# Expert layer: scatter of a tile's output queued two tiles behind the gather instead of four, and down weights loaded with rows dealt over the partitions

## The diff under test

Three edits. The down weights (rows of 4 KB) are loaded so that partition p of a slab gets rows p and 128 + p instead of two neighbouring rows; gate and up weights keep neighbouring rows. The transposes of the hidden rows take 128 neighbouring columns each, to match. In GpSimd's list, gather m is followed by scatter m-2 instead of scatter m-4, so two scatters instead of four follow the last gather.

```diff
@@ expert (SyncE)
                 half = w[0, bass.ds(e, 1), j * rows_:(j + 1) * rows_, :]
-                return half.rearrange("a (p k) n -> p (a k) n", p=P)
+                if w.shape[-1] == F:
+                    return half.rearrange("a (p k) n -> p (a k) n", p=P)
+                return half.rearrange("a (k p) n -> p (a k) n", p=P)
@@ GpSimd
             for m in range(2, NE):
                 gather(m)
-                if m >= 4:
-                    scatter(m - 4, e_row[:, m - 4:m - 3])
-            for m in range(NE - 4, NE):
-                scatter(m, e_row[:, m:m + 1])
+                scatter(m - 2, e_row[:, m - 2:m - 1])
+            scatter(NE - 2, e_row[:, NE - 2:NE - 1])
+            scatter(NE - 1, e_row[:, NE - 1:NE])
@@ turn_hid (TensorE)
                 for k in range(4):
-                    last_ = T.transpose(p6[:, k * P:(k + 1) * P], e_hid.rearrange("t (h p k) -> t h k p", h=2, k=2)[:, k // 2, k % 2, :], ident)
+                    last_ = T.transpose(p6[:, k * P:(k + 1) * P], e_hid[:, k * P:(k + 1) * P], ident)
                 last_.then_inc(hid_turned, 1)
```

## The computation

```python
hid = silu(ragged_dot(xs, w_gate, sizes)) * ragged_dot(xs, w_up, sizes)
ys = ragged_dot(hid, w_down, sizes) * ws[:, None]
out = zeros_like(t).at[tok].add(ys)      # xs = t[tok], rows sorted by expert
```

## Baseline

| | |
|---|---|
| median of three runs | 1365.69 us (1364.45 to 1367.44) |
| profiled execution: time, span | 1365.69 us, 1363.8 us |
| TensorE busy | 1246.7 us (91%) |
| VectorE busy | 877.4 us (64%) |
| ScalarE busy | 712.1 us (52%) |
| GpSimd busy | 195.4 us (14%) |
| DMA traffic | 316.19 MB, mean 232 GB/s |

### Profiler output for the unedited kernel

One profiled execution on the slowest core, in us unless ns is written; L12 is line 12 of the kernel. 1 busy time (PEld: TensorE's weight loads), 2 busy tenths in 40 slices (PEclk: granted clock), 3 DMA queues, 4 the chain that ended last, 5 costly groups with the idle time before them and its releaser, 6 DMA issues.

```text
span 1363.8 us, 17952 instructions
## 1 busy us (share of the span) xinstructions
PE 1246.7 (91%) x6113; PEld 1027.5 (75%) x6113; DVE 877.4 (64%) x1001; ACT 712.1 (52%) x833; POOL 195.4 (14%) x211
## 2 busy tenths in 40 slices
PE   6999999999999999999818999999999999999970
PEld 5878777788887878788716888878877877777860
DVE  5445445577434444465545998878888888888843
ACT  4444333433333333232225777777777777777732
POOL 3200000000000000003340222212111111111114
PEclk9999999999999999999958999999999999999985
DMA  9251112345334242543545999999999999999916
GB/s 318 99 187 51 55 69 85 132 157 176 116 105 143 93 173 87 210 169 127 208 156 205 371 377 374 371 360 357 369 361 363 370 358 352 369 364 365 362 56 255
DMA packets 78319, 316.19 MB, mean 232 GB/s; under 512 B 12624, under 2 KB 13824, under 8 KB 53664
## 3 DMA queue, kind: packets, MB, share of 16 engines
q1 hardware_dynamic: 67232, 295.28, 58.5%
q0 software_dynamic: 10720, 19.82, 5.6%
q10 hardware_dynamic: 288, 0.07, 0.0%
HBM read 282.32 MB, written 49.56 MB: 243 GB/s over the span
## 4 chain that ended last, share of the span: by engine, by line
PE 90%; issue 3%; DMA 2%; POOLq 1%; POOL 1%; ACT 1%; DVE 1%; DVEq 0%; ACTq 0%; SPq 0%
PE pA L441 26%; PE pA L443 25%; PE pA L442 25%; PE pX L1688 2%; PE pA L1507 2%; PE pX L1523 2%; PE p L1703 1%; PE p L1514 1%; PE p L1598 1%; PE pX L1589 1%; PE p L1635 1%; DMA raw<-in_w_in_dram 1%; DMA xgt<-h_d,xgt 1%; PE p L1629 1%; POOLq L805 1%
## 5 line engine op out<-in xcount | busy, mean ns | idle before, releaser
L441 PE MATMUL pA<-whi,sth 128*128 128x512 f32 (+1 forms) x1152 | 469.0, 407 | 33.8 <-issue 23.9
L443 PE MATMUL pA<-whi,stl 128*128 128x512 f32 (+1 forms) x1152 | 447.4, 388 | 0.0
L442 PE MATMUL pA<-wlo,sth 128*128 128x512 f32 (+1 forms) x1152 | 445.3, 387 | 0.0
L429 DVE TENSOR_TENSOR wlo<-raw,whi 128x2048 fp32r<-128x2048 f32 x120 | 272.8, 2287 | 41.7 <-ACT whi L422 35.5
L441 PEld LDWEIGHTS pA<-whi,sth 128*128 128x128 f32 x1152 | 219.2, 190 | 88.0 <-issue 45.7
L429 DVE TENSOR_TENSOR wlo<-arena,whi 128x2048 fp32r<-128x2048 f32 x95 | 217.0, 2288 | 63.8 <-ACT whi L422 61.1
L442 PEld LDWEIGHTS pA<-wlo,sth 128*128 128x128 f32 x1152 | 219.3, 190 | 44.4 <-issue 5.7
L422 ACT ACTIVATE whi<-raw 128x2048 fp32r<-128x2048 f32 x120 | 229.4, 1917 | 44.8 <-DMA raw<-in_expert_w_down_dram 29.7
L443 PEld LDWEIGHTS pA<-whi,stl 128*128 128x128 f32 x1152 | 218.3, 189 | 45.7
L422 ACT ACTIVATE whi<-arena 128x2048 fp32r<-128x2048 f32 x95 | 182.6, 1922 | 70.1 <-DMA arena<-in_expert_w_up_dram 46.7
L441 PE MATMUL pA<-whi,bth 128*128 128x512 f32 x384 | 154.1, 401 | 7.5 <-DVE btl L1361 5.6
(11 more groups left out here) (187 smaller groups left out, 1104.9 us busy)
## 6 DMA issues: line engine op xcount, KB each, us to landing
arena<-in_expert_w_gate_dram SPq DMA_DIRECT2D x62, 1024.0 KB, 14.1
raw<-in_expert_w_down_dram SPq DMA_DIRECT2D x62, 1024.0 KB, 14.1
raw<-in_expert_w_up_dram SPq DMA_DIRECT2D x33, 1024.0 KB, 13.5
arena<-in_expert_w_up_dram SPq DMA_DIRECT2D x31, 1024.0 KB, 14.0
raw<-in_w_in_dram SPq DMA_DIRECT2D x15, 1024.0 KB, 8.0
arena<-in_x_dram SPq DMA_DIRECT2D x8, 512.0 KB, 4.0
z_d<-arena SPq DMA_DIRECT2D x8, 512.0 KB, 2.7
arena<-ao_d SPq DMA_DIRECT2D x16, 256.0 KB, 2.7
```

What stands on the lines that cost most here:

```text
L429: nc.vector.tensor_sub(wlo[:, base % SPLIT_SLOTS, :], raw_slots[slot], whi[:, base % SPLIT_SLOTS, :].bitcast(F32)).then_inc(lo_conv, 1)
L441: nc.tensor.matmul(out_ap, hi[:, k, :], wh, start=first, stop=False)
L442: nc.tensor.matmul(out_ap, hi[:, k, :], wl, start=False, stop=False)
L443: return nc.tensor.matmul(out_ap, lo[:, k, :], wh, start=False, stop=last)
```

## Measured

New time over old: 1.0622, so slower.

| | before | after |
|---|---|---|
| median | 1366.37 us (1364.45 to 1367.44) | 1451.43 us (1446.36 to 1455.41) |
| ratio, 95% interval | | 1.0622 (1.0582 to 1.0662) |
| profiled execution: time, span | 1365.69 us, 1363.8 us | 1457.19 us, 1455.4 us |
| TensorE busy | 1246.7 us (91%) | 1276.7 us (88%) |
| turn of tile 2 to turn of tile 31, for each of 29 steps | 18.63 us | 21.73 us |

The change makes the kernel 6.2% slower. Up to the expert loop the two executions run alike (the turn of tile 1 is at 735.73 us before and at 733.42 us after), and the 29 steps account for 29 x 3.10 = 90 us of the 91.6 us between the spans. (The profiled execution of the changed kernel was 6 us slower than its median.)

A forecast was written before the change was run, and what follows sets the result against it. TensorE bounds the expert loop, DMA queues close behind. Steps of 17.7 us plus 2.5 late plus 1.6 clock give about 21.8, 3.3 over today; 29 steps add 95 to 1366: 1461, shaded to 1450 us, range 1385 to 1520.

The forecast's parts named there:

- The deadline: Expert loop: 7.1 us from the gather's earliest start to the turn; landings 4.0 to 13.1 us; turn taken 2.5 us late.
- an undisturbed step: Expert loop: a step without late slabs, 17.7 us, against 18.51 us each over thirty steps before the change.
- its sum of 1461 us: Whole kernel: 1366 us plus 95 us for 29 longer steps, shaded to 1450 us for gathers that land sooner.
- the other case that the prediction named: Expert loop: if the gather's rows wait behind the scatter's, the turn comes about 4 to 5 us late.
- The clock: TensorE in the expert loop: each wait for a gather lets the clock fall, an estimated 1.6 us more per step.
- What limits the step: Expert loop: 2.5 us late plus 1.6 us of clock on 17.7 us, about 21.8 us per step.
- The step that failed: Down weights' new row order and its transposes: same bytes and columns, given nothing, at most a microsecond or two in all.
- The prediction's strongest way to the other side: Expert loop: 4 KB down-weight rows let gathers land within 7 us, nothing waits, 1360 us; chance of faster 0.04.
- the lateness: Expert loop: the turn waits for the gather, taken as 2.5 us per step.

## Afterwards

### Why the prediction was right

**The main cause.** The reordered GpSimd list issues the gather for tile m+1 only after the output of tile m-2 has been written, in the same step in which TensorE must turn tile m+1. The gather lands 2.8 us too late on the mean of 29 steps (TensorE waits 80.5 us for it in all), and the time goes from 1366.4 to 1451.4 us. With the scatter set one place later, m-3 instead of m-2, the gather was still issued right behind a scatter and landed even more slowly (11.3 us), but a step ahead of its use: 1372.0 us. With the old list put back the kernel took 1368.3 us. With the list alone changed it took 1496.2 us.

**The deadline.** A gather lands when its data is there, counted from the start of its issue. The prediction counted, in an undisturbed step, 7.1 us between the gather's earliest start and the turn, set landing times of 4.0 to 13.1 us against it, and took the turn as 2.5 us late. Measured: 2.8 us. It expected the landing to ease because longer steps relieve the DMA queues, and took 11 us off its sum of 1461 us for that. The landing rose instead, from a median of 8.7 us to 10.1 us. Two effects work against each other here. With the gather issued ahead of the scatter the kernel took 1374.2 us and the landing 9.0 us at the median; with the pair as in the changed kernel but a step ahead of its use it was 11.3 us, at the same load (weight slabs landed in 14.5 us in both). So the scatter in front, with the start 2.4 us later in the step that goes with it, adds 2.3 us, which is the other case that the prediction named. Against those 11.3 us the changed kernel's 10.1 us, with most weight slabs landing in 8 to 9 us, agrees with the easing; no run changed the load alone. The Trainium skill, "DMA: Bandwidth & Descriptors", says in the section "Queues, rings and completion order" that a DMA engine takes turns between queues packet by packet, and in the section "Two DMAs through the same engine are not ordered" that within one queue of one engine descriptors start in order; the 2.3 us agree with the second, and no run here shows the first.

**The clock.** It charged 1.6 us of lower clock to every step. The size of one such loss is right (10.1 us from turn to scatter instead of 8.5; a stretch of 10.1 us after a wait of 2.74 us was granted 0.83 on the mean), but it came in 18 of 29 steps, so 1.0 us on the mean. After a wait of 3.72 us the clock stayed at 1.00, so the length of the wait alone does not tell. In the slow steps the gather also landed sooner, in 10.06 us instead of 10.51, so that one of them lengthened the cycle by 1.2 us. With 20 extra transposes of the identity in each wait the granted clock of the loop went from 0.95 to 1.00 and the time from 1451.4 to 1435.5 us. The Trainium skill, "TensorE: Matmul & The Clock Gate", section "Part 1: The HAM clock gate", has activity release a throttle that idleness brings back (1.2 GHz idle, 2.4 GHz busy); the run with the extra transposes agrees.

**What limits the step.** It added the lateness to TensorE's own step of 17.7 us and got 21.8 us. The steps measured 21.73 us (18.63 before). The trace shows the same length as a cycle in which the gate and up products do not take part: 9.54 us from turn to scatter, 1.9 us to the gather's start, 10.23 us of landing. This form is the better one to calculate with, since each of its terms is a duration that a trace can give; the sum over TensorE needs a guess of how late the gather is.

**The step that failed.** The prediction gave the new row order of the down weights nothing, a microsecond or two at most. Alone it did cost little: 2.7 us. But together with the late gather it takes 45 us off: 1496.2 us without it, 1451.4 us with it, through gathers that land 1.22 us sooner and a way from turn to scatter that is 0.32 us shorter. The larger part of the difference in landing is in the steps at the full clock, where it is 10.51 us instead of 12.85; in the slow steps it is 10.06 instead of 10.78. The prediction's strongest way to the other side, 4 KB rows that let the gather through sooner, had the right sign and far too much size, 1360 us. Why the rows of the down slabs do this stays open. Shorter pieces of the other slabs do not add to it: with the gate and up slabs in 4 KB pieces as well (same bytes and work, but other rows of the weights multiplied), the landing moved by 0.12 us and the time to 1442.4 us. The down slabs are the ones issued just when scatter and gather start (the issue of one pair stands at 1037.60 us, between a scatter at 1037.05 and a gather at 1039.29), which would make them the ones that count, but that was only argued. That the total came within 2 us of the forecast is therefore in good part luck: the reordering without its rows, which is all that the sum was made of, measured 46 us above the forecast, and within the sum the clock was charged 0.6 us too much per step and the lateness 0.3 us too little, with 11 us taken off for a landing that rose.

### What to carry to other kernels

In a list of DMAs that one engine issues in order, an entry that waits holds back everything behind it; ask for each load at what moment its wait lets it go and how many microseconds remain until its use, and set the landing time under load against that. Where a late load closes a cycle, add up the cycle (here turn, down product, scaling, two issues, landing) instead of the busiest engine. If such a load must share a queue and a moment with a store, issue the load first: here that alone gave back 77 of 85 us, and one place more between the load and its use, with the store still in front, gave back 79.

### What the runs showed of the hardware

- With a scatter issued just ahead on the same queue, which also puts its start 2.4 us later in the step, the gather took 2.3 us more to land: 11.3 us at the median with the scatter in front, 9.0 us with the gather in front, weight slabs landing in 14.5 us in both kernels.
- After the change most weight slabs landed in 8 to 9 us instead of 14, and the gather in 10.1 us at the median instead of 8.7. The lighter load did not make up for the scatter in front.
- With waits of 1.7 to 4.0 us for the gather the way from turn to scatter took 10 us or more in 18 of 29 steps and about 8.5 us in the others (a wait of 3.72 us was followed by a stretch at 1.00, one of 2.74 us by a stretch at 0.83), and 20 transposes of the identity in the wait kept the clock at 1.00.
- Issuing a gather took GpSimd 1.03 us at the median before and 2.44 us in the changed kernel, right behind a scatter (1.93 us right behind a scatter when it was issued a step ahead of its use); with the gather first it was 1.56 us, and the scatter behind it went to 3.06 us.
- Turning the hidden rows from 128 neighbouring columns instead of every second column cut the weight load of these transposes from 201 to 140 ns. No gain in time showed: with this and the new row order alone the kernel took 1368.3 us beside 1365.6 us.
